# Scale columns summed on TensorE as their weights land, bias rows between the first tiles, and output weights loaded ahead of the last head's values

## The diff under test

Three things. The first scale columns are no longer summed on VectorE: their weights come in four loads, and TensorE multiplies each block with silu(c) and adds up in PSUM, after 20 matmuls that are there for its clock. The six bias rows move from ahead of the first products to between them, the load of `hot` moves from ScalarE's queue to SyncE's behind the first weights, and the fifth tile gets a bank of its own. In the attention the load of the first half of the output weights stands ahead of the last head's values.

```diff
+    SUMMED = EARLY - 1
+    FIRST_PARTS = 4
+    WARM = 20
+    PART = DB // FIRST_PARTS
...
+        def bank(u):
+            return ps[u.n] if u.n < 4 else ps_t[1] if u.n == 4 else ps[(u.n - 1) % 4]
...
+                def load_first():
+                    at = slice(EARLY_COLUMN[0], EARLY_COLUMN[0] + BANK)
+                    for part in range(FIRST_PARTS):
+                        n, b = divmod(part * PART, HB)
+                        sp.dma_start(ada[:, n, b:b + PART], ada_v[:, part * PART:(part + 1) * PART, at]
+                                     ).then_inc(first_in[part], 16)
...
                 for half in range(2):
-                    load_ada(2 * half)
-                    load_ada(2 * half + 1)
+                    if half:
+                        sp.dma_start(hot[:], ins["buckets"]).then_inc(hot_in, 16)
+                        load_ada(2)
+                        load_ada(3)
+                    else:
+                        load_first()
                     load_x(sp, 0, half)
...
                 act.dma_start(rel[0:BUCKETS, :], ins["rel_bias"]).then_inc(rel_in, 16)
-                act.dma_start(hot[:], ins["buckets"]).then_inc(hot_in, 16)
...
                 load_small()
+                for d in range(HB):
+                    scaled_hi(0, d)
+                    split(0, d)
+                x_squares(0, 0)
                 act.wait_ge(hot_in, 16)
                 for n in range(2):
                     round_hot(n)
-                for n in range(ROWS):
+                act.wait_ge(x_in[1], 16)
+                x_squares(0, 1)
+                for d in range(HB, DB):
+                    scaled_hi(0, d)
+                    split(0, d)
+                    bias_row(d - HB)
+                    if d - HB + 2 < ROWS:
+                        round_hot(d - HB + 2)
+                for n in range(HB, ROWS):
                     bias_row(n)
-                    if n + 2 < ROWS:
-                        round_hot(n + 2)
                 act.wait_ge(row_ok, ROWS)
                 act.dma_start(scr.bias_row, row[:]).then_inc(row_out, 16)
-                for half in range(2):
-                    for d in range(half * HB, (half + 1) * HB):
-                        scaled_hi(0, d)
-                        split(0, d)
-                    if half == 0:
-                        for n in range(2):
-                            act.wait_ge(x_in[n], 16)
-                            x_squares(0, n)
-                act.wait_ge(row_out, 16)
                 for d in range(DB):
                     scaled_hi(1, d)
+                act.wait_ge(row_out, 16)
...
-                dve.wait_ge(first_d, 3)
-                sum_early(0)
                 dve.wait_ge(vec_mm, 1)
...
+                def first_columns(part):
+                    pe.wait_ge(first_in[part], 16)
+                    for b in range(part * PART, (part + 1) * PART):
+                        for j in range(EJ):
+                            mm = nc.tensor.matmul(ps_b[:, j:j + 1], ada[:, b // HB, b % HB, j * P:(j + 1) * P],
+                                                  keep.c_silu[:, b:b + 1], start=False, stop=(b == DB - 1 and j == EJ - 1))
+                    mm.then_inc(part_mm, 1)
...
                 def product(u):
-                    before = units[u.n - 4]
-                    if before.n < PEND:
+                    before = units[u.n - (4 if u.n > 8 else 5)]
+                    if u.n == 4:
+                        pe.wait_ge(row_ok, ROWS)
+                    elif before.n < PEND:
                         pe.wait_ge(pend_ok, before.n + 1)
...
                 pe.wait_ge(const_ok, 1)
-                pe.wait_ge(first_d, 6)
-                for n in range(ROWS):
-                    bias_row(n)
-                pe.wait_ge(ident_ok, 4)
-                pe.wait_ge(small_in, 16 * SMALL)
-                nc.tensor.transpose(ps_vec[:, 0:VECTORS], vectors[:], keep.ident[0:VECTORS, 0:VECTORS]).then_inc(vec_mm, 1)
-                early_columns(0)
+                nc.tensor.matmul(ps_b[:, 0:EJ], keep.ones[:], shift_w[:, 0:EJ], start=True, stop=False)
+                for _ in range(WARM):
+                    nc.tensor.matmul(ps_t[0][:, 0:P], keep.ones[:], keep.ones[:], start=True, stop=True)
+                pe.wait_ge(first_d, 3)
+                for part in range(FIRST_PARTS):
+                    if part == FIRST_PARTS - 1:
+                        pe.wait_ge(ident_ok, 4)
+                        pe.wait_ge(small_in, 16 * SMALL)
+                        nc.tensor.transpose(ps_vec[:, 0:VECTORS], vectors[:], keep.ident[0:VECTORS, 0:VECTORS]
+                                            ).then_inc(vec_mm, 1)
+                    first_columns(part)
+                pe.wait_ge(part_mm, FIRST_PARTS)
+                pe.sem_inc(mod_mm, 1)
                 pe.wait_ge(mod_d, 1)
-                pe.wait_ge(row_ok, ROWS)
                 keep_busy(nc, keep, ps_t[0][:, 0:P], 8)
                 for d in range(DB):
...
+                    if d == HB - 1:
+                        pe.wait_ge(first_d, 6)
+                        bias_row(0)
+                        bias_row(1)
+                    if HB <= d < HB + ROWS - 2:
+                        bias_row(d - HB + 2)
...
                 for h in range(1, HEADS):
                     if h + 1 < HEADS:
                         load_bias(h + 1)
+                    if h == HEADS - 1:
+                        load_wo(0)
                     load_v(h)
                     if h + 2 < HEADS:
                         load_qk(h + 2)
-                    if h == HEADS - 1:
-                        load_wo(0)
                 load_wo(1)
```

More of the change, by code:

```diff
@@ L406, in project @@
         ps_vec = ps[2]
+        def bank(u):
+            return ps[u.n] if u.n < 4 else ps_t[1] if u.n == 4 else ps[(u.n - 1) % 4]
+        first_in = [sem(f"first_in{i}") for i in range(FIRST_PARTS)]
+        part_mm = sem("part_mm")
         c_in = sem("c_in")
@@ L529, in _ @@
             def _(sp):
+                def load_first():
[4 more added lines that the diff above has]
+                                     ).then_inc(first_in[part], 16)
                 def load_ada(n):
                     m, half = divmod(n, 2)
-                    if n >= ADA_BUFS:
-                        sp.wait_ge(acc_ok, DB * ((n - ADA_BUFS) // 2) + HB * (half + 1))
+                    if n in (ADA_BUFS, ADA_BUFS + 1):
+                        sp.wait_ge(part_mm, (half + 1) * FIRST_PARTS // 2)
+                    elif n > ADA_BUFS:
+                        sp.wait_ge(acc_ok, HB * (half + 1))
                     at = slice(EARLY_COLUMN[m], EARLY_COLUMN[m] + BANK)
@@ L564, in hand_on @@
                     sp.wait_ge(row_out, 16)
-                    sp.wait_ge(acc_ok, (EARLY + LATES) * DB)
+                    sp.wait_ge(acc_ok, (SUMMED + LATES) * DB)
                     shared.load_bias(sp, scr, 0)
@@ L610, in load_late @@
                     else:
-                        pool.wait_ge(acc_ok, DB * (EARLY + m - 1))
+                        pool.wait_ge(acc_ok, DB * (SUMMED + m - 1))
                     at = slice(2 * D + m * LATE_N, 2 * D + (m + 1) * LATE_N)
@@ L618, in load_w @@
                     if chunk == W_CHUNKS - 2:
-                        pool.wait_ge(acc_ok, DB * (EARLY + LATES))
+                        pool.wait_ge(acc_ok, DB * (SUMMED + LATES))
                     else:
@@ L695, in held @@
                     act.wait_ge(unit_mm, u.n + 1)
-                    nc.scalar.copy(pend(u), ps[u.n % 4][:]).then_inc(pend_ok, 1)
+                    nc.scalar.copy(pend(u), bank(u)[:]).then_inc(pend_ok, 1)
                 def x_squares(g, half):
@@ L719, in squares @@
                     act.wait_ge(whole_ok, u.n + 1)
-                    nc.scalar.activation(ps[u.n % 4][:], kn[:], ACT.Square).then_inc(sq_ok, 1)
+                    nc.scalar.activation(bank(u)[:], kn[:], ACT.Square).then_inc(sq_ok, 1)
                 def deviations(u):
@@ L774, in _ @@
                 for half in range(2):
-                    act.wait_ge(acc_ok, DB * EARLY)
+                    act.wait_ge(acc_ok, DB * SUMMED)
                     x_squares(2, half)
@@ L824, in sum_early @@
                         if b % HB == 0:
-                            dve.wait_ge(ada_in[n % ADA_BUFS], 16 * (n // ADA_BUFS + 1))
+                            dve.wait_ge(ada_in[n % ADA_BUFS], 16 * (n // ADA_BUFS + (n % ADA_BUFS >= 2)))
                         c, w = keep.c_silu[:, b:b + 1], ada[:, n % ADA_BUFS, b % HB]
@@ L829, in sum_early @@
                         else:
-                            dve.wait_ge(acc_ok, m * DB + b)
+                            dve.wait_ge(acc_ok, (m - 1) * DB + b)
                             a = nc.vector.scalar_tensor_tensor(out=out, in0=w, scalar=c, in1=out, op0=ALU.mult, op1=ALU.add)
@@ L847, in sum_late @@
                         else:
-                            dve.wait_ge(acc_ok, (EARLY + m) * DB + b)
```

(14 more changed lines are left out.)

## The program it belongs to

```python
mod = silu(c) @ w_ada[0] + b_ada[0]                      # (6 * 1024,)
shift1, scale1, gate1, shift2, scale2, gate2 = split(mod, 6)
h = rms_norm(x, norm_mix) * (1 + scale1) + shift1
q, k, v = split(h @ w_qkv, 3)                            # 8 heads, 2 maps of 64
s = q @ k.T + rel_bias[t5_bucket(dist)]                  # causal, per head and map
p = softmax(s[map 0]) - lam * softmax(s[map 1])
o = rms_norm(p @ v, sub_gain) * (1 - lambda_init)
x = x + gate1 * (o @ w_o)
h = rms_norm(x, norm_mlp) * (1 + scale2) + shift2
x = x + gate2 * (relu(h @ w1) ** 2 @ w2)
```

## Baseline

| What | Value |
|---|---|
| time, median of 3 runs | 833.06 us (830.25 to 833.44) |
| profiled execution, its own time | 834.01 us |
| its span, slowest core (core 6) | 832.2 us |
| spans of the others | 804.5 (core 4) to 831.7 us (core 1) |
| granted TensorE clock, core 6 / core 4 | 0.950 / 0.992 |
| TensorE, VectorE, ScalarE busy | 95%, 62%, 38% |
| granted clock, core 6, 120 to 180 us | 0.81 |
| granted clock, core 6, 590 to 600 us | 0.74 |
| twelve bias row matmuls (10.75 to 17.3 us) | 7.3 us busy |
| first product matmul of the projection | at 22.66 us |
| a 128x512 product matmul at 24.51 us, at 25.47 us | 0.63 us, 0.40 us |
| eight matmuls of values (256 columns) at 570.46 us | 1.89 us |

### Profiler output for the unedited kernel

How to read it: one execution, slowest core, us unless ns; L and a number is a source line. 1 busy time by engine, 2 the same in 40 slices (tenths; PEclk the granted TensorE clock), 3 DMA queues, 4 the chain that set the end, 5 groups by cost and what they waited for, 6 DMA issues and landing times. The chain is left out here.

```text
span 832.2 us, 10358 instructions; the slowest of 8 cores (804.5 to 832.2 us)
## 1 busy us (share of the span) xinstructions
PE 788.0 (95%) x3952; PEld 640.6 (77%) x3952; DVE 514.6 (62%) x931; ACT 319.3 (38%) x501; POOL 52.8 (6%) x73
## 2 busy tenths in 40 slices
PE   4999999999999999999999879997698999999998
PEld 2888887888878888887777546665577899999997
DVE  3897486556786568775223478887258755444554
ACT  4745133222242222541101146754655544444441
POOL 0000202000020000400000000000221000000000
PEclk9987888889999999999999999999699999999999
DMA  8881856343446343520765297893843665556611
GB/s 250 247 276 71 254 165 204 107 138 101 141 137 200 97 137 96 179 94 25 181 176 174 70 291 252 287 307 119 267 135 119 190 228 174 174 197 203 202 51 51
DMA packets 82311, 140.79 MB, mean 169 GB/s; under 512 B 4820, under 2 KB 57125, under 8 KB 78117
## 3 DMA queue, kind: packets, MB, share of 16 engines
q1 hardware_dynamic: 73376, 108.03, 41.5%
q0 software_dynamic: 8640, 31.46, 11.6%
q10 hardware_dynamic: 246, 0.64, 0.3%
HBM read 121.03 MB, written 19.08 MB: 168 GB/s over the span
## 5 line engine op out<-in xcount | busy, mean ns | idle before, releaser
L1146 PE MATMUL ps_p<-w_hi,h_hi 128*128 128x512 f32 x544 | 228.7, 420 | 1.8 <-DVE done L934 1.5
L1146 PE MATMUL ps_p<-w_lo,h_hi 128*128 128x512 f32 x544 | 222.2, 409 | 0.0
L1146 PE MATMUL ps_p<-w_hi,h_lo 128*128 128x512 f32 x544 | 222.1, 408 | 0.0
L1146 PEld LDWEIGHTS ps_p<-w_hi,h_hi 128*128 128x128 f32 x544 | 113.4, 208 | 27.8 <-DVE done L934 5.6
L1146 PEld LDWEIGHTS ps_p<-w_hi,h_lo 128*128 128x128 f32 x544 | 113.1, 208 | 21.8
L1146 PEld LDWEIGHTS ps_p<-w_lo,h_hi 128*128 128x128 f32 x544 | 113.4, 209 | 19.9 <-issue 0.5
L1997 DVE TENSOR_TENSOR w_lo<-w_raw,w_hi 128x2048 fp32r<-128x2048 f32 x16 | 36.7, 2292 | 72.3 <-ACT w_hi L1965 72.3
L720 ACT ACTIVATE ps_p<-kn 128x512 f32<-128x512 f32 x36 | 21.7, 602 | 155.5 <-DVE kn L934 155.5
L2037 PE MATMUL ps_h<-h_hi,w_hi 128*128 128x256 f32 x256 | 72.5, 283 | 1.2 <-PEq L1691 1.2
L262 ACT ACTIVATE sc<-sc,low 128x2048 f32<-128x2048 f32 (+1 forms) x32 | 50.3, 1581 | 59.3 <-DVE low L251 59.3
L2037 PE MATMUL ps_h<-h_hi,w_lo 128*128 128x256 f32 x256 | 72.5, 283 | 0.0
(11 more groups left out here) (201 smaller groups left out, 1156.9 us busy)
## 6 DMA issues: line engine op xcount, KB each, us to landing
w_raw<-in_mlp_w SPq DMA_DIRECT2D x32, 1024.0 KB, 6.1
ada_late<-in_w_ada POOLq DMA_DIRECT2D x16, 1024.0 KB, 6.1
bias<-bias_row SPq DMA_DIRECT2D x8, 2048.0 KB, 15.2
ada_early<-in_w_ada SPq DMA_DIRECT2D x8, 1024.0 KB, 13.2
k_t<-done SPq DMA_DIRECT2D x32, 256.0 KB, 2.4
k_keys<-k_t SPq DMA_DIRECT2D x8, 1024.0 KB, 9.7
v_keys<-v SPq DMA_DIRECT2D x8, 1024.0 KB, 7.4
v<-done SPq DMA_DIRECT2D x25, 256.0 KB, 2.6
```

What stands on the lines that cost most here:

```text
L1146: mm = nc.tensor.matmul(ps[u.n % 4][:], h[:, half, d, tokens], w[:, d], start=(d == 0 and k == 0), stop=(d == DB - 1 and k == 2))
```

## A guess before measuring

TensorE, busy 95% of the span, was taken as the bound, so time moves where it idles on the path: 833 - 12.4 (attention's end) + 1 (head), about 821.5 us; range 814 to 827 us.

## Measured

Change in run time: +2.4%.

The kernel got slower: 852.33 us (median of 4 runs, 851.69 to 852.96) against 832.21 us (830.25 to 833.44), ratio 1.0239 with a 95% interval of 1.0213 to 1.0266. The forecast was 821.5 us.

What follows compares the result with a forecast made beforehand.

Steps and rivals of the forecast that it cites:

- the new head of the projection: Start of the projection: scale columns on TensorE and bias rows among the products, together put at +1 us.
- The load of the output weights: Attention's end: weights issued some 15 us earlier, landing near 570 us before ScalarE comes at 571.6 us; -12.4 us.
- ScalarE's 15.7 us wait: Attention's end: ScalarE waits for the output weights ahead of its copies of p; the earlier load was to end this.
- TensorE's 11.1 us: Attention's end: TensorE's wait for ScalarE's copies of p, forecast to go entirely.
- 12.4 us in all: Attention's end: the 11.1 us wait plus about 1.3 us from eight matmuls behind the gap returning towards 1.89 from 3.62 us.
- a gain of 2.5 us from the scale columns on TensorE: Head: columns ending at 18 us, not near 19.4, gain near 1.5 us; warmer first products give 1 us.
- 3 us for the bias rows among the products: Head: bias rows, free in idle time before, now cost TensorE some 3 us among products.
- 2 us of wait ahead of the fifth token tile: Head: the fifth tile needs the last row and then h, perhaps a 2 us wait.
- what was won ahead of the second half of x mostly waited away: Head: second half of x lands at 31.3 us as before, so gains ahead of it are mostly lost waiting.
- an estimate of 9: Head: eight blocks of fp32 columns on TensorE take about 9 us warm, 15 us cold.
- the strongest way to the other side: Lower granted clock takes back freed TensorE time while the head loses 5 us waiting for ScalarE: 835 us; slower, chance 0.03.

Runs made afterwards that it cites:

- the 900 us run: Fourth run of the whole change repeated unaltered, beside the kernel before; 900.0 us with all four cores of one die at 0.83, the other three runs 831.6 to 833.3 us.

## Looking back

### Why the prediction was wrong

Two steps failed. The clock of TensorE stood in the sum with nothing, and a second slow stretch of it took 19.2 us; that is the main cause of the measured 852 us. And the new head of the projection, put at +1 us, cost 8.4 us. Either would have been enough to miss: without the second slow stretch the change would have come out at about 833 us (an estimate, 852.3 less 19.2), outside the range of 814 to 827 us.

**The load of the output weights: right.** It was forecast that issuing the load of the first output weights ahead of the last head's values would take away ScalarE's 15.7 us wait and with it TensorE's 11.1 us, 12.4 us in all. With this alone changed the kernel gained 8.5 us in runs at full clock (810.5 against 819.0 us) and 10.4 us by the median over pairs of cores without a stretch at 0.81 (806.4 against 816.8 us). The stretch from the last scores to the first output product fell from 36.1 and 39.4 us to 27.9 us. The size was a little too large; it was read off the core with the longest wait, and another had waited 7.8 us.

**The head: mis-sized.** The forecast was +1 us: a gain of 2.5 us from the scale columns on TensorE, against 3 us for the bias rows among the products and 2 us of wait ahead of the fifth token tile, with what was won ahead of the second half of x mostly waited away. These terms don't add up to +1 us; they give +2.5 us, and up to +5 us if the gain is waited away. With the new head and without the earlier load the kernel took 8.4 us more in runs at full clock (829.5 against 821.1 us). The price of the rows was about right (2.8 us at 0.23 us a matmul, somewhat more with the steps between them and the products), so was the wait (2.7 us). The gain was not there: the columns ran from 9.2 to 20.0 us, 10.8 us for an estimate of 9. On core 0 the granted clock went to 0.50 at 12.6 us, with TensorE busy on matmuls of one column, and came back at 26.3 us. The first product came at 23.6 us on a core where it had come at 21.9 us, and at 22.8 us for 22.7 us on another. And a term was missed: after the wait TensorE worked at a granted clock of 0.50, on all eight cores of the kernel after, for 3.4 to 6.8 us. With the columns put back on VectorE, the 20 matmuls gone and the rows left between the tiles, 7.2 us of the loss stayed, so the rows with the wait behind them are the main part of it and the columns the lesser (2.6 us).

**The clock: the step that cost most.** The forecast named a lower clock only as the strongest way to the other side, with 835 us and a chance of 0.03, as if the one stretch at 0.81 in the projection were all there could be. The main cause of the measured 852 us is a second stretch of some 163 us at a granted clock of 0.81 (a hold), beginning with the MLP, where the kernel before ran at 1.00. It made the same MLP take 202.8 us in place of 183.6 us (+19.2 us). The second stretch was on all eight cores of the profiled execution, 162.3 to 162.8 us long; in every other profile, of the kernel before and of every variant, the MLP took 183.6 to 184.1 us. Load and head by themselves nearly cancel: in a later sitting, with no hold on either side, the change took 819.1 us and the kernel before 821.1 us.

The mean clocks of its four timed runs say that this was no accident of the profiled one: in each, two to four of the four pairs of cores were at 0.911 to 0.919, the clock of two holds, and the others at 0.946 to 0.953, that of one. The kernel before had one hold or none on each core in its profiled execution there.

**What stays open.** Why the change got a second hold in all of its first four runs and the kernel before, by its 830 to 833 us, did not. In the three later sittings no profile of the change, of the load alone or of the head alone showed a hold at the start of the MLP, and the kernel before itself took 845 to 851 us in 3 of 39 runs, with one pair of cores at 0.920 to 0.932. Two reasons were tried and don't do it by themselves: the missing idle stretch (with the earlier load alone no hold began in the MLP) and the 20 early matmuls (added alone to the kernel before: ratio 0.9992, held pairs in 4 of 10 runs against 5 of 19).

A third is that the two cores of a pair reach the MLP close together. No run was made that brings this about by itself. The change's first four runs speak for it: eleven pairs of cores with two holds had spans 1.3 to 3.0 us apart, and the five with one had spans 3.4 to 7.5 us apart. As the MLP took 202.6 to 203.0 us on every core of the profiled execution, the spans differ by about what the starts of the MLP differ. But it isn't enough either: in the runs of the change in later sittings (the 900 us run left out) sixteen pairs were 1.6 to 3.0 us apart, and none had a second hold. In the first sitting the kernel before had a hold in the projection on three of four pairs, and its 830 to 833 us suggest one in every run; the parts were never run under such conditions. So a combination of these, the chip or chance is not ruled out, and the change can't be said to have caused the second hold.

The Trainium skill (TensorE: Matmul & The Clock Gate, Part 1: The HAM clock gate) tells of a peak-current limiter that takes a whole die to 13/16 of the clock and keeps it there while the load lasts. The level agrees with the 0.81 of these rows. The rest does not: pairs of one die differed (0.949 and 0.983), and the holds ended after 159 to 164 us in the middle of full load. Here the measurement decides. By the page's rule the whole MLP of both kernels would have been slow, and they would have differed by load and head alone.

### What to carry to other kernels

On a full eight-core kernel, first count the holds of each core (stretches at 0.81 in the clock row) and price one from the trace; here it was 13.6 us in the projection and 19 us in the MLP, more than either half of the change was worth. Compare two kernels only between runs or pairs of cores with the same number of holds, and repeat them in another sitting: the same change had a ratio of 1.0239 in the first, 1.0135 in the next and 0.9983 in the last. Work taken out of idle time in front and put among full matmuls costs its own time and what its consumer makes others wait: here some 3 us of rows became 7.2 us.

### What the runs showed that was not expected

- Holds come to pairs of cores (0 and 1, 2 and 3, and so on), in a length that hardly varies (159 to 164 us). The profiles have 17 of them. Fifteen begin 3.6 to 5.3 us after the later core of the pair has gone to full work: at 27.6 to 29.4 us, behind its first product of the projection at 23 to 25 us; at 59 to 60 us, behind its fifth tile at 55 to 57 us; at 650 to 653 us, behind its first MLP matmul at 645 to 648 us. One begins 7.8 us after, at 31.5 us, and one at 117.5 us, behind nothing that stands out.
- A granted clock of 0.81 does not make matmuls 1.23 times as long. In the projection 128x512 matmuls start every 0.23 us at 1.00, every 0.26 us at 0.81 and every 0.43 us at 0.50, and in the MLP 150 us held 848 matmuls for 957, 1.13 times the time for each.
- At the start of a kernel the clock row does not show half speed. Without the 20 matmuls core 0 did 48 matmuls of one column in 10.4 us while the row says 1.00; in the kernel after 16 of them took 3.5 us at 0.50, which is the same pace.
- Whether holds come changes with the chip or the sitting, and from run to run: the kernel before took 830 to 833 us in all four first runs, and 819 to 823 us in 24 of 39 later ones.
- With TensorE busy 10.79 of 11 us on matmuls of one column, its granted clock was 0.50 from 12.6 us on, 0.66 in the mean of the stretch (core 0 of the kernel after; stretch, us, busy us of TensorE, its weight loads, VectorE, ScalarE and GpSimd, granted clock, DMA share, GB/s):

```profile
9.00:20.00 11.00, 10.79 (x65) 10.75 (x65) 0.23 (x1) 0.00 (x0) 0.00 (x0) 0.66 1.03 330
```
